# Reordering three engines' programs in the first mixer block and at the ends of the FFN stages

### Which function is being tuned?

```python
def first_block(x, ...):
    hn = rms_norm(x, mix_norm_g[l])
    proj = hn @ w_in[l]
    ...
    o_gla = gla_mixer(...)          # norm over 64, times silu(out_gate)
    o_conv = conv_mixer(...)
    o_diff = diff_attention(...)    # 4 heads
    mix = jnp.concatenate([o_gla, o_conv, o_diff], axis=-1)
    x = x + mix @ w_out[l]
    x = x + hier_moe(rms_norm(x, ffn_norm_g[l]), ...)

def diff_attention(...):            # per head, 2 score maps of 256 x 256
    p = jax.nn.softmax(s, axis=-1)
    a = p[:, :, 0] - lam * p[:, :, 1]
    o = a @ v                       # 128 columns a head
    o = rms_norm(o, subln_g) * (1.0 - lambda_init)

def second_block(x, ...):
    for l in range(2):
        h = ada_norm(x, ...)
        x = x + 0.5 * mod[...] * swiglu(h, ffn_w13[l, 0], ffn_w2[l, 0])
        h = ada_norm(x, ...)
        x = x + mod[...] * token_mixer(h, ...)
        h = ada_norm(x, ...)
        x = x + 0.5 * mod[...] * swiglu(h, ffn_w13[l, 1], ffn_w2[l, 1])
    return rms_norm_2(x, final_g)
```

### What was edited?

Only the order of operations within an engine's list is changed; each operation stays as it is.

- First block, TensorE: the scores of head 1 come before the turn of pair 2, the turn of the mix before the values of head 0, the values of head 2 before the turn of head 0; the pieces k = 6 and 7 of the output projection come after the turn of head 3.
- First block, ScalarE: the exponentials of head 0 come before turned pair 2, and the splits of units 14 and 15 and the squares and probabilities around them are put in another order.
- First block, VectorE: the gated norm of the linear attention comes before the maxima of head 1, and the splits of units 13 to 15 stand at other places among the operations of the heads.
- FFN ends, TensorE: for t = 1 the half c = 0 runs over j = 8, 9, 10 first and c = 1 after it; `norm_pe` stands between j = 8 and j = 9 of c = 1.
- Before a mixer, ScalarE: the second split (`n + 2`) comes ahead of the turned tiles of t = 0 and the third (`n + 3`) ahead of the last square; VectorE: `add(1, 0)` comes ahead of the split `n + 1`.

```diff
--- before.py
+++ after.py
@@ -753,12 +753,12 @@
         scores(0)
         turn_pair(1)
         chunk("F", 1, 1)
+        scores(1)
         turn_pair(2)
-        scores(1)
         turn_pair(3)
         turned_probs(0)
+        turn_mix(0)
         values(0)
-        turn_mix(0)
         scores(2)
         out(0, range(0, 4), 0, A("pj", M0, "F"))
         turned_probs(1)
@@ -767,8 +767,8 @@
         scores(3)
         out(1, range(0, 4), 0, V("pj", M0, "F"))
         turned_probs(2)
+        values(2)
         turn_head(0)
-        values(2)
         out(0, range(0, 4), 1, A("pc", M0, 2))
         turned_probs(3)
         turn_head(1)
@@ -776,11 +776,10 @@
         out(0, range(4, 6), 0)
         turn_head(2)
         out(1, range(4, 6), 0)
-        out(0, range(6, 7), 0)
         turn_head(3)
-        out(1, range(6, 7), 0)
-        for c in range(2):
-            out(c, range(7, 8), 0)
+        for k in (6, 7):
+            for c in range(2):
+                out(c, range(k, k + 1), 0)
         out(1, range(0, 4), 1)
         out(0, range(4, 8), 1)
         self.norm_pe(pe, MOE, 0)
@@ -992,8 +991,8 @@
         act.wait_ge(*V("yn"))
         act.activation(v["y"], v["y"], ACT.Silu).then_inc(*A.done("m2"))
         turned_pair(1)
+        exps(0)
         turned_pair(2)
-        exps(0)
         turned_pair(3)
         probs(0)
         mixed(0)
@@ -1003,14 +1002,14 @@
         probs(1)
         mixed(1)
         head_squares(0)
-        self.split_act(act, 14)
-        head_squares(1)
         exps(3)
         probs(2)
+        head_squares(1)
         mixed_head(0)
+        self.split_act(act, 14)
+        probs(3)
         self.split_act(act, 15)
         head_squares(2)
-        probs(3)
         mixed_head(1)
         head_squares(3)
         mixed_head(2)
@@ -1242,36 +1241,36 @@
         glang = self.row("glang").unsqueeze(1).unsqueeze(1).to_broadcast([128, 2, 4, 64])
         dve.wait_ge(*A("og"))
         step(dve.tensor_tensor(v["og"], v["og"], glang, ALU.mult))
+        dve.wait_ge(*G("ors"))
+        step(dve.tensor_tensor(o, o, wide(s8, 4, 64), ALU.mult))
+        dve.tensor_tensor(o, o, v["og"], ALU.mult).then_inc(*V.done("mg"))
         maxima(1)
         blend(0)
         chunk("F")
-        dve.wait_ge(*G("ors"))
-        step(dve.tensor_tensor(o, o, wide(s8, 4, 64), ALU.mult))
-        dve.tensor_tensor(o, o, v["og"], ALU.mult).then_inc(*V.done("mg"))
         mixed(0)
         self.split_dve(dve, 12)
         maxima(2)
         blend(1)
         emit(0)
-        self.split_dve(dve, 13)
         head_mean(0)
-        emit(1)
         mixed(1)
         maxima(3)
+        self.split_dve(dve, 13)
         blend(2)
+        emit(1)
         head_norm(0)
         head_mean(1)
-        blend(3)
-        head_norm(1)
         emit(2)
         mixed_head(0)
+        blend(3)
         self.split_dve(dve, 14)
+        head_norm(1)
+        self.split_dve(dve, 15)
         head_mean(2)
         mixed_head(1)
         emit(3)
         head_norm(2)
         head_mean(3)
-        self.split_dve(dve, 15)
         mixed_head(2)
         head_norm(3)
         mixed_head(3)
@@ -1774,12 +1773,11 @@
             self.ffn_down_pe(pe, l, i, j, (0, 1))
         for j in range(8, 11):
             self.ffn_down_pe(pe, l, i, j, (0,))
-        self.ffn_down_pe(pe, l, i, 8, (1,))
         for c in range(2):
-            for j in (9, 10):
+            for j in range(8, 11):
+                if c == 1 and j == 9 and st != STAGES[-2]:
+                    self.norm_pe(pe, AFTER[st], 0)
                 self.ffn_down_pe(pe, l, i, j, (1,), (c,))
-            if c == 0 and st != STAGES[-2]:
-                self.norm_pe(pe, AFTER[st], 0)
 
     def ffn_down_pe(self, pe, l, i, j, ts, cs=(0, 1)):
         st = ("f", l, i)
@@ -1823,11 +1821,11 @@
         self.square_act(act, ns, 0)
         if ns[0] == "m":
             self.ahead_act(act, n + 1)
+            self.ahead_act(act, n + 2)
             self.turned_act(act, ns, 0)
             self.square_act(act, ns, 1, (0,))
-            self.ahead_act(act, n + 2)
+            self.ahead_act(act, n + 3)
             self.square_act(act, ns, 1, (1,))
-            self.ahead_act(act, n + 3)
             self.turned_act(act, ns, 1)
             return
         self.ahead_act(act, n + 1)
@@ -1869,8 +1867,8 @@
         add(0, 1)
         self.rstd_dve(dve, ns, 0)
         if ns[0] == "m":
+            add(1, 0)
             self.ahead_dve(dve, n + 1)
-            add(1, 0)
             self.turned_dve(dve, ns, 0)
             add(1, 1)
             self.ahead_dve(dve, n + 2)
```

### Where does the old version spend its time?

How to read it: one execution, slowest core, us unless ns; L and a number is a source line. 1 busy time by engine, 2 the same in 40 slices (tenths; PEclk the granted TensorE clock), 3 DMA queues, 4 the chain that set the end, 5 groups by cost and what they waited for, 6 DMA issues and landing times. The chain is left out here.

```text
span 1531.5 us, 21156 instructions
## 1 busy us (share of the span) xinstructions
PE 1496.9 (98%) x8530; PEld 1282.8 (84%) x8530; DVE 1156.7 (76%) x1593; ACT 792.0 (52%) x1124; POOL 26.3 (2%) x31
## 2 busy tenths in 40 slices
PE   8997999999999999999999999999999999999998
PEld 6885988888888888878788888888888787888886
DVE  6797698888877977767678887778877676778654
ACT  7546564444455553556456554455534655465541
POOL 0021000000000000000000000000000000000000
PEclk9999999999999999999999999999999999999999
DMA  8123387777747787543237876677776333367550
GB/s 340 69 97 114 138 308 294 291 293 307 265 179 273 278 288 265 215 162 114 83 138 271 287 267 255 239 288 261 272 274 240 138 113 108 138 237 244 180 191 28
DMA packets 57008, 327.07 MB, mean 214 GB/s; under 512 B 6592, under 2 KB 6976, under 8 KB 27456
## 3 DMA queue, kind: packets, MB, share of 16 engines
q1 hardware_dynamic: 55440, 322.76, 57.3%
q10 hardware_dynamic: 1472, 2.97, 0.5%
HBM read 324.65 MB, written 1.05 MB: 213 GB/s over the span
## 5 line engine op out<-in xcount | busy, mean ns | idle before, releaser
L286 DVE TENSOR_TENSOR wlo<-raw,whi 128x2048 fp32r<-128x2048 f32 (+2 forms) x236 | 533.7, 2265 | 104.7 <-ACT whi L279 103.9
L279 ACT ACTIVATE whi<-raw 128x2048 fp32r<-128x2048 f32 (+2 forms) x236 | 445.8, 1895 | 150.6 <-PE ps L1541 141.8
L1306 PE MATMUL ps<-hreg_r,whi 128*128 128x512 f32 x1760 | 420.1, 391 | 0.8 <-DVE mix L1480 0.4
L1306 PEld LDWEIGHTS ps<-hreg_r,whi 128*128 128x128 f32 x1760 | 324.1, 188 | 64.6 <-issue 0.7
L1315 PEld LDWEIGHTS ps<-hreg_r,wlo 128*128 128x128 f32 x1760 | 225.4, 191 | 8.3
L1315 PE MATMUL ps<-hreg_r,wlo 128*128 128x256 f32 x1760 | 228.8, 283 | 0.0
L1474 ACT ACTIVATE mix<-ps 128x512 f32<-128x512 f32 x109 | 65.2, 598 | 277.5 <-PE ps L1315 277.5
L321 DVE CUSTOM_DVE_ANT_0 adaw<-adaw,crow,colp 128x1024 f32<-128x1024 f32 x144 | 182.6, 1279 | 23.4 <-DMA adaw<-in_wada 23.2
L1533 PE MATMUL ps<-whi,ireg_r 128*128 128x512 f32 x480 | 149.6, 392 | 1.1 <-ACT ireg_r L1434 1.1
L1537 PE MATMUL ps<-wlo,ireg_r 128*128 128x512 f32 x480 | 148.0, 389 | 0.0
L1541 PE MATMUL ps<-whi,ireg_r 128*128 128x512 f32 x480 | 147.9, 389 | 0.0
(11 more groups left out here) (357 smaller groups left out, 1653.6 us busy)
## 6 DMA issues: line engine op xcount, KB each, us to landing
raw<-in_wu SPq DMA_DIRECT2D x230, 1024.0 KB, 5.7
adaw<-in_wada SPq DMA_DIRECT2D x144, 512.0 KB, 5.0
raw<-in_wu SPq DMA_DIRECT2D x4, 568.0 KB, 5.7
raw<-in_wu SPq DMA_DIRECT2D x2, 544.0 KB, 5.4
x<-in_x SPq DMA_DIRECT2D x2, 512.0 KB, 4.4
out<-hreg SPq DMA_DIRECT2D x2, 512.0 KB, 2.7
crow<-in_c ACTq DMA_DIRECT2D x1, 512.0 KB, 7.7
greg<-in_cst ACTq DMA_DIRECT2D x1, 512.0 KB, 14.5
```

The source lines that it names most:

```text
L279: act.activation(self.whi[:, m, 0:width], self.raw[:, n % NRAW, 0:width], ACT.Copy).then_inc(*self.A.done("hi", n))
L286: dve.tensor_tensor(self.wlo[:, m, 0:width], self.raw[:, n % NRAW, 0:width], self.whi[:, m, 0:width].bitcast(F32), ALU.subtract).then_inc( ...
L1306: pe.matmul(self.ps[:, b, :], self.whi[:, m, c:c + 128], self.hboth[:, kt], start=kt == 0, stop=False)
```

### How fast was the old version?

| | |
|---|---|
| median of 3 runs | 1536.17 us (1533.72 to 1540.08) |
| the profiled execution's own time | 1533.72 us |
| its span in the profile | 1531.5 us |
| PE busy | 1496.9 us (98%) |
| DVE busy | 1156.7 us (76%) |
| ACT busy | 792.0 us (52%) |
| DMA, mean over the span | 214 GB/s |

### Faster or slower?

Run time went up by 0.93%.

The changed kernel took 1545.93 us (median of six runs, 1544.49 to 1556.85) against 1535.47 us for the kernel before. The ratio is 1.0093, with a 95% interval from 1.0063 to 1.0121: slower by 0.9%. It is taken over fast runs alone, so one run of the kernel before that took 2496.36 us counts in its median but not in the ratio. Nor is the ratio the quotient of the two medians, which is 1.0068 (10.5 us): 1.0093 is 14 us. All 27 executions of the changed kernel on record in this comparison have a median of 1550.83 us.

The account below looks back on a forecast made before the run. TensorE, busy 98% of the span, was taken to set the pace. The terms 5.8 + 1.7 + 0.5 = 8.0 us were taken as 7.5 us, giving 1543.7 us, slower by 0.49%; range 1536.5 to 1549.

Parts of the forecast that it names:

- The entry to a mixer: At each of two mixer entries, ScalarE's earlier split delays the turned tiles: about 2.9 us each, 5.8 us in all.
- Between two FFNs: Between two FFNs, w2 unit 8 is released 2.7 us later, so VectorE's turned tiles come late: 1.7 us, once.
- The first block: In the first block, some 2 us gained by head 1, then heads 1 to 3 turn later: net 0.5 us slower.
- The sum: Over the whole kernel, mixers 5.8, between FFNs 1.7 and first block 0.5 make 8.0 us, taken as 7.5 us.
- small waits partly hide: Over the whole kernel, such small waits were said to hide in part, so 8.0 us was taken as 7.5 us.

Follow-up runs that it names:

- the second comparison: The whole changed kernel, without an edit, run again beside the kernel before on another chip: 1546.54 us against 1535.04 us, ratio 1.0072.

### Why the prediction named the causes and missed the size

The main cause of the slowdown is the new order at the ends of the FFNs. TensorE releases a weight buffer there two half units later, and ScalarE splits one more unit of weights ahead of the turned tiles; either one makes those tiles late, and TensorE waits for them at the start of the next stage. With only the FFN ends changed the kernel took 1544.35 us against 1536.55 us, with TensorE's order of halves alone 1543.51 us, and with only the first block changed 1537.97 us. ScalarE's order alone made the span of a profiled execution 4.7 us longer at equal clock.

**The entry to a mixer (size right, one of two causes left out).** The prediction said that ScalarE's split of block B's first unit, placed ahead of the turned tiles, would have to wait for the buffer of w2 unit 9, end near 635.3 us and leave TensorE 2.3 us idle, 2.9 us in all, at each of two mixers. In the trace it starts at 632.96 and ends at 634.9, TensorE waits 2.28 us, and its start times slip by 2.5 to 2.8 us at each entry. Moving that split alone reproduced both steps, with ScalarE idle for 4.73 us until TensorE released the buffer. Putting it back in the changed kernel took the wait away and cut each step to 1.0 us. What was left out is that TensorE's order costs at the mixers as well: alone it makes a wait of 1.3 us and a step of 2.35 us at each, because the split of block A's second unit depends on the late release of unit 8. That the size came out right with one cause missing is partly luck: the two delay the same tiles, so they cost 2.8 us together.

**Between two FFNs (wait right, cost too low).** It was said that TensorE's new order of halves releases w2 unit 8 two half units later, so that VectorE's remainder split ends later and its turned tiles follow, for 1.7 us once. (The end of that split was given as 985.2 us; 980.43 + 2.7 + 2.29 is 985.4.) The wait is there, 1.7 us in one piece, in the changed kernel and with TensorE's order alone, and it is absent with ScalarE's order alone. But TensorE's start times slip by 2.6 us there with TensorE's order alone, as the second norm also starts later, and by 3.2 us in the changed kernel, where the clock was low just behind the wait.

**The first block (sign right, size low).** It was put at 0.5 us slower: a gain of 2 us by head 1, given back later. At first the changed order gains: the wait of 3.9 us for the first turned probabilities shrinks to 1.0 us, and the scores of head 2 start at 120.76 us instead of 123.60 us (part of that is a low clock there before). Then three waits (1.6 us for a remainder of the weights, 1.6 us for a normed head, 2.0 us for a head's low part) take 5.2 us, against 1.4 us before at the same lines. At its norm TensorE was 1.4 us late, and with the first block alone changed the kernel took 1.4 us more by the medians. The three waits are where the prediction had them: VectorE idle for the squares of head 0 ahead of a split, and splits ahead of the head norms.

**The sum (the step that failed).** The terms made 8.0 us: 5.8 for the mixers, 1.7 between the FFNs, 0.5 for the first block. The runs show about 5.5, 2.6 and 1.4 us, 9.5 us together. The prediction then took half a microsecond off, on the idea that small waits partly hide, and called the result the edge of a visible difference. They did not hide: at equal clock (two profiled executions, one of each kernel, both at 0.997) the spans are 1531.5 us before and 1539.8 us changed, 8.3 us, and over many executions the difference at equal clock is 10 us, as worked out below. The ratio was 1.0093, clearly slower.

The other part was not in the sum at all: no term stood for TensorE's clock, though the profile page before shows full clock in nearly every slice, so that there was little to gain and much to lose. In the profiled execution after, the mean clock was 0.990, matmuls of 128x512 took 0.63 us in the low stretches against 0.39 us at full clock, and TensorE's busy time was 10.1 us longer for the same matmuls. Not all of that is time lost. The same kernel at a mean clock of 0.997 had 9.3 us less busy time, but a span only 6.7 us shorter, as TensorE then waited more: 1.40 us instead of 0.34 us behind the low stretch at 745 us, for instance.

**What the clock's share is.** Over all timed and profiled executions, those of the changed kernel run from 1542.12 us at a mean clock of 0.997 to 1556.85 us at 0.984, and those of the kernel before from 1533.28 us at 0.997 to 1540.34 us at 0.988. Where both ran with a clock between 0.994 and 0.996 the means are 1544.8 us (nine runs) and 1534.8 us (twelve runs): 10 us. So 8 to 10 us belong to the waits with what follows from them, and the rest of the 14 us of the first comparison to lower clocks in it. Whether the change lowers the clock on average stays open. Against it: in the second comparison, on another chip, its mean clock was 0.994 against 0.993, and the difference was 11.5 us by the medians and 0.72% by the ratio, (1.0072 - 1) x 1535 = 11 us. For it: in the profiled executions of the kernels with a changed order the clock fell within 2 us of the end of four of the fifteen new waits of over 1 us at these places, once between the FFNs in each of two executions of the changed kernel and at both mixer entries with only the FFN ends changed. There a mixer entry cost 4.0 us instead of 2.8 us. The kernel before has no low stretch at these places in its profiled execution.

In the Trainium skill, the page "TensorE: Matmul & The Clock Gate", section "What's actually happening", says that the gate knows two states, half and full, and that one kernel can show different numbers of slow matmuls at its start from run to run. The traces show the two levels (a granted clock of 0.50 and of 1.00) and such a difference in the middle of a kernel: two executions of the changed kernel have mean clocks of 0.990 and 0.997. The same page of the Trainium skill, section "HAM oscillation — how this bites in real kernels", ties the fall of the clock to long idle gaps. The low stretch that began at 745.3 us had none ahead of it; there the measurement decides.

### What carries over to other kernels?

Work placed ahead of critical work is safe only when its own operand is there already: look up which release it waits for, and where in the bottleneck's program that release stands, before moving it. Moving the release itself does the same harm, as the order of TensorE's halves showed. In this kernel, with one engine busy 98% of the time, no slack hid a wait of 2 us; such terms are not to be discounted without a row that shows the slack. Beside the wait, count what restarts behind it: here a wait of 1.7 us became a step of 2.6 us. For differences below 1%, compare executions at equal granted clock, and put the spread of the clock into the range.

### What did the runs show of the hardware?

The clock fell with TensorE fully busy by the profile. In the changed kernel it was low for 6.8 us from 745.3 us (length, busy time of each engine, and PEclk 1.00 and then 0.50):

```profile
736.00:745.28 9.28, 9.28 (x69) 8.23 (x68) 4.24 (x7) 3.83 (x9) 0.00 (x0) 1.00 0.39 139
745.28:752.11 6.83, 6.83 (x21) 5.11 (x21) 3.70 (x12) 1.88 (x9) 0.00 (x0) 0.50 0.07 30
```

This is the work just ahead of it and in it, from TensorE's timeline:

```profile
741.95 0.39 PE L2146 MATMUL ps<-ireg 128*128 128x64 f32 x2
742.18 1.92 PE L2260 MATMUL ps<-rs,ireg 128*128 128x32 f32 x16
744.03 0.93 PE L2113 MATMUL ps<-ireg 64*128 64x128 f32 x8
744.89 2.60 PE L2117 MATMUL ps<-greg,cst 1*128 1x128 f32 x8
747.41 0.61 PE L2121 MATMUL ps<-bm 128*128 128x128 bf16 x4
747.78 0.78 PE L477 MATMUL ps<-whi,hreg_r 128*128 128x512 f32 x1
748.35 0.63 PE L478 MATMUL ps<-whi,hreg_r 128*128 128x512 f32 x1
```

Ahead of the fall stand matmuls of 32 and 64 columns, of 64 rows and of one row, without a gap. The eight matmuls with one row took 2.60 us here and 1.57 us in the execution of the same kernel that kept the full clock:

```profile
745.36 1.57 PE L2117 MATMUL ps<-greg,cst 1*128 1x128 f32 x8
746.87 0.40 PE L2121 MATMUL ps<-bm 128*128 128x128 bf16 x4
```

The same instructions in the second mixer met a low clock in the same execution (0.74 from 1290 to 1300 us). What makes one execution keep the clock and another lose it over the same work is not shown by any run.
